# Where the chunk scores of the next head are made in an HGRN stage: behind the input projection, or ahead of the norm

**Trace summary.** How to read it: one execution, slowest core, us unless ns; L and a number is a source line. 1 busy time by engine, 2 the same in 40 slices (tenths; PEclk the granted TensorE clock), 3 DMA queues, 4 the chain that set the end, 5 groups by cost and what they waited for, 6 DMA issues and landing times.

```text
span 4900.9 us, 51632 instructions
## 1 busy us (share of the span) xinstructions
PE 4166.6 (85%) x19300; PEld 2546.4 (52%) x19300; DVE 2542.7 (52%) x6173; ACT 665.6 (14%) x1422; POOL 2252.0 (46%) x2052
## 2 busy tenths in 40 slices
PE   8988998888889888899889888899999875666677
PEld 6866867755446577555456577555546541000001
DVE  3522038777533588655533488654552397454420
ACT  1112011122100111122210111122210010000000
POOL 0000001145665322577665322466664546777765
PEclk9999998889999999999999999999999985666689
DMA  4311434468999866899899865789889978999998
GB/s 166 111 43 50 147 143 158 138 217 275 332 355 383 309 219 212 293 329 349 312 340 378 322 231 205 253 312 320 295 317 357 370 267 301 408 408 405 408 377 346
DMA packets 369527, 1367.51 MB, mean 279 GB/s; under 512 B 41088, under 2 KB 45440, under 8 KB 361856
## 3 DMA queue, kind: packets, MB, share of 16 engines
q0 software_dynamic: 294912, 1073.87, 59.5%
q1 hardware_dynamic: 73216, 286.14, 16.1%
q10 hardware_dynamic: 1152, 4.19, 0.2%
HBM read 1359.85 MB, written 4.19 MB: 278 GB/s over the span
## 4 chain that ended last, share of the span: by engine, by line
PE 50%; DVE 17%; POOL 13%; DMA 10%; issue 7%; ACT 2%; DVEq 0%; PEldq 0%; SPq 0%; PEld 0%; ACTq 0%; POOLq 0%
PE PS L477 49%; DMA ARENA<-in_v,ARENA 9%; POOL ARENA L1645 7%; POOL ARENA L1655 7%; DVE ARENA L1147 3%; ACT ARENA L879 1%; PE PS L784 1%; DVE ARENA L1327 1%; DVE ARENA L1442 1%; DMA ARENA<-in_wout 1%; DVE ARENA L1332 1%; DVE ARENA L1319 1%; DMA ARENA<-in_wc 1%; DVE ARENA L1386 1%; DVE ARENA L1545 1%
## 5 line engine op out<-in xcount | busy, mean ns | idle before, releaser
L477 PE MATMUL PS<-ARENA 128*128 128x256 f32 (+6 forms) x15184 | 3425.0, 461 | 645.6 <-DMA ARENA<-in_v,ARENA 417.5
L477 PEld LDWEIGHTS PS<-ARENA 128*128 128x128 f32 (+2 forms) x15184 | 2044.6, 176 | 1892.9 <-DMA ARENA<-in_v,ARENA 973.5
L1645 POOL DMA_INDIRECT ARENA<-in_u,ARENA x1024 | 1175.7, 1148 | 2195.8 <-DVE ARENA L1147 1161.9
L1147 DVE CUSTOM_DVE_ANT_0 ARENA<-ARENA 128x1024 f32<-128x1024 f32 x1024 | 1224.7, 1219 | 332.4 <-DMA ARENA<-in_u,ARENA 331.6
L1655 POOL DMA_INDIRECT ARENA<-in_v,ARENA x1024 | 1076.1, 1051 | 435.4 <-issue 261.2
L879 ACT ACTIVATE ARENA<-PS 128x256 f32<-128x256 f32 (+5 forms) x610 | 262.1, 443 | 2558.6 <-PE PS L477 2548.5
L1545 DVE TENSOR_REDUCE ARENA<-PS 128x1 f32<-128x144 f32 (+7 forms) x128 | 99.2, 775 | 625.0 <-PE PS L477 624.8
L477 PE MATMUL PS<-ARENA,ckvn 128*128 128x128 f32 (+1 forms) x1536 | 202.8, 281 | 9.8 <-ACT ARENA L1042 9.2
L477 PE MATMUL PS<-krT,ARENA 64*128 64x512 f32 (+3 forms) x448 | 194.1, 513 | 0.0
L477 PE MATMUL PS<-ckvn,ARENA 128*128 128x512 f32 (+2 forms) x512 | 179.4, 471 | 7.0 <-ACT ARENA L879 5.9
L477 PEld LDWEIGHTS PS<-ARENA,ckvn 128*128 128x128 f32 (+1 forms) x1536 | 172.9, 178 | 21.4 <-ACT ARENA L1042 11.5
(11 more groups left out here) (149 smaller groups left out, 1884.3 us busy)
## 6 DMA issues: line engine op xcount, KB each, us to landing
ARENA<-in_whg SPq DMA_DIRECT2D x128, 512.0 KB, 4.8
ARENA<-in_wmix SPq DMA_DIRECT2D x96, 512.0 KB, 6.6
ARENA<-in_wmix SPq DMA_DIRECT2D x32, 1024.0 KB, 5.7
ARENA<-in_wpq SPq DMA_DIRECT2D x64, 512.0 KB, 5.3
ARENA<-in_wh SPq DMA_DIRECT2D x64, 448.0 KB, 4.8
ARENA<-in_u,ARENA POOLq DMA_INDIRECT x1024, 6.5
ARENA<-in_v,ARENA POOLq DMA_INDIRECT x1024, 6.6
ARENA<-in_wc SPq DMA_DIRECT2D x28, 512.0 KB, 7.8
```

The lines of the kernel that those rows point to most:

```text
L477: return pe.matmul(out, lhsT, rhs, start=start, stop=stop, skip_group_check=True)
L1147: dve.tensor_tensor_reduce(UR[slot], UR[slot], HB2[B // NB % 2][:, B % NB, :], 1.0, 0.0, ALU.mult, ALU.add, GA[B % 2][:, k:k + 1]).then_in ...
L1645: pool.indirect_dma_start(UR[n % NU], None, a["u"], bass.IndirectOffsetOnAxis(ap=EIDX2[part % 2][:, B % NB, k:k + 1], axis=0)).then_inc(go ...
```

**Starting point.**

- device time, median of 3 runs (lowest, highest): 4919.69 us (4912.6, 4929.4)
- profiled execution: its own time, its span: 4902.7 us, 4900.9 us
- mean granted TensorE clock: 0.899 of full speed
- TensorE matmul busy: 4166.6 us (85%)
- VectorE busy: 2542.7 us (52%)
- ScalarE busy: 665.6 us (14%)
- GpSimd busy: 2252.0 us (46%)
- chain that ended last, by engine: PE 50%, DVE 17%, POOL 13%, DMA 10%, issue 7%
- one dot product of `u_dot` (L1147), x1024: mean 1219 ns

**Task.**

```python
def hgrn2_branch(q, f_logit, inp, gate, lower_bound, valid, norm_gain):
    ...
    q_dec = qc * jnp.exp(bc)
    k_intra = kc * jnp.exp(-bc)
    k_state = kc * jnp.exp(b_last - bc)
    scores = jnp.where(causal, jnp.einsum('bhnck,bhnsk->bhncs', q_dec, k_intra), 0.0)
    o_intra = jnp.einsum('bhncs,bhnsv->bhncv', scores, ic)
    def step(state, xs):
        qd, ks, iv, dec = xs
        o = jnp.einsum('bhck,bhkv->bhcv', qd, state)
        state = dec[..., None] * state + jnp.einsum('bhck,bhcv->bhkv', ks, iv)
        return state, o
    ...
    o = rms_norm(o, norm_gain.reshape(HG_HEADS, HG_DV)).reshape(B, P, HG_WIDTH)
    return (o * jax.nn.silu(gate.astype(f32))).astype(q.dtype)
```

**Change tried.** M1 and M2 leave the start of `head` and become a function of their own, called for the next head after its keys are turned and before this head's norm matmul. The masks move on VectorE to the place right behind the copy of the turned keys. Since M1 and the norm sum share bank 4, M1 now waits for the square root of the head before this one, and the norm matmul waits until M1's mask has been applied. The first head of each part gets its scores and masks ahead of the loop. No operation is added or taken away.

```diff
-                def head(g, h, following):
+                def within_chunks(g):
                     pe.wait_ge(sem["ki"], g + 1)
                     pe.wait_ge(sem["qd16"], g + 1)
-                    pe.wait_ge(sem["std"], g)
+                    pe.wait_ge(sem["sc"], g)
+                    if g:
+                        pe.wait_ge(sem["std"], g - 1)
                     for b in range(NB):
                         last = mm(bank(4)[:, cols(b)], ki[:, cols(b)], qd16[:, cols(b)], True, True)
                     last.then_inc(sem["M1"], 1)
...
                         last = mm(bank(5)[:, cols(b)], ks16[:, cols(b)], qd16[:, cols(b)], True, True)
                     last.then_inc(sem["M2"], 1)
 
+                def head(g, h, following):
                     pe.wait_ge(sem["sc"], g + 1)
                     pe.wait_ge(sem["isb"], g + 1)
                     pe.wait_ge(sem["y1"], g)
...
                         turn_keys(g + 1)
                     if part:
                         rank_scores(PH * (part - 1) + h)
+                    if following:
+                        within_chunks(g + 1)
                     until(goal(part, "hgrn", (h + 0.9) / HG))
                     pe.wait_ge(sem["sq"], g + 1)
+                    if following:
+                        pe.wait_ge(sem["sA"], g + 2)
                     mm(bank(4), ones, sqh, True, True).then_inc(sem["ms"], 1)
                     if following:
                         all_of(project(g + 1, "I"))
...
                 turn_keys(HG * part)
+                within_chunks(HG * part)
                 for h in range(HG):
...
-                def head(g, h, following):
+                def masks(g):
                     dve.wait_ge(sem["M1"], g + 1)
                     tt(sc, bank(4), C[:, C_MA:C_MA + TOK], ALU.mult).then_inc(sem["sA"], 1)
                     dve.wait_ge(sem["M2"], g + 1)
                     dve.wait_ge(sem["sA"], g + 1)
                     dve.copy_predicated(sc, MB[:], bank(5)).then_inc(sem["sc"], 1)
+
+                def head(g, h, following):
                     dve.wait_ge(sem["D"], g + 1)
...
                         queries(g + 1)
                         turned_keys(g + 1)
+                        masks(g + 1)
                     until(goal(part, "hgrn", (h + 0.9) / HG))
                     rank_on(100)
...
                 turned_keys(HG * part)
+                masks(HG * part)
                 for h in range(HG):
```

**Estimate beforehand.** The prediction took TensorE's wait for VectorE's masks as the bound, merely moved to M1: 4 us lost in part 0 and 4 us gained in parts 1 to 3 sum to about zero, giving 4920 us, between 4898 and 4943.

**Outcome.** New time over old: 0.994, so faster.

Five runs of each, side by side: 4888.15 us (4878.8 to 4898.52) after, 4915.8 us (4905.3 to 4929.4) before. The ratio is 0.994, with a 95% interval from 0.9921 to 0.996. The change made the kernel faster by about 28 us, 0.6%.

A forecast was written before the change was run, and what follows sets the result against it.

The forecast's parts named there:

- forecast of no change: Whole kernel: 4920 us, between 4898 and 4943; chance 0.5 of staying within 0.3%, 0.24 of faster, 0.26 of slower.
- the rival, by which the gain comes from the masks' earlier place on VectorE: Old order with TensorE's wait filled: pairs of late heads stay at 23 to 25 us, time 4910 to 4930; no chance given.
- The wait for the masks turns into a wait in front of M1.: Head's end: TensorE's 91.5 us of mask waits over 32 heads move from before the output matmul to before M1.
- Part 0 loses 0.6 us a head, 4 us in all.: Part 0, key copy's end to output matmul: 4.5 us becomes 5.1, lost in each of 7 heads.
- In parts 1 to 3, dot products leave the path and v matmuls come on it, for 0.2 us gained a head.: 21 heads, key copy to output matmul: mean of 1.3 dot products and half a v pair; 4 us gained in all.
- The sum is about zero.: Whole kernel: part 0's loss of 4 us cancels the 4 us gained in parts 1 to 3; 4920 us.
- The way to a faster kernel: mostly two dot products and no v matmuls, 4896 us.: Parts 1 to 3: 1.3 us gained in 21 heads, less 4; faster by over 0.3% had chance 0.24.

**Why the forecast of no change was wrong: the wait moved, and TensorE's half clock moved with it.**

**Main cause.** The change gains about 25 us because TensorE runs less of the hgrn stages at half clock (1.2 instead of 2.4 GHz), not because there is less work or less waiting. Before, TensorE stood 4 to 5.6 us in most heads of parts 1 to 3, waiting for the masks; in or just behind this wait its granted clock fell, stayed half for mostly 7 to 14 us (by the trace's clock records), and that stretch reached into the first of the eight pairs of chunks, beside which the next head's projections run. After, TensorE stands 3 to 5.8 us ahead of the scores; the half clock lies around the scores, the norm sum and the input projection, for 3 to 7 us, and is over before the first state update, with which the pairs begin. The eight pairs of a head went from 540.1 to 495.8 us in all over the 24 heads of these parts. The time at half clock in the three stages, worked out from their lengths and mean granted clocks as 2 x (1 - clock) x length, was 84 + 56 + 56 = 196 us before (299.7 us at 0.86, 309.9 and 308.9 at 0.91) and 34 + 49 + 42 = 125 us after (280.4 at 0.94, 304.3 at 0.92, 303.3 at 0.93). The stages shrank from 918.5 to 888.0 us.

**What shows it.** Matmuls of constants put into the old kernel's wait, with its order kept, took the three stages from 918.5 to 861.4 us and the kernel to a ratio of 0.993 (0.9904 to 0.9956). The same filling in the changed kernel took them to 858.6 us and a ratio of 0.9898. With the clock up in both, the old and the new order are equal within 3 us there. With the masks alone moved forward on VectorE and TensorE's order kept, the first state update of these 24 heads came 14 us earlier in all, but the pairs took 552.0 us and the three stages 915.9 us. What they win in front of the pairs is given back in the pairs at half clock. So the mechanism is shown by a run that adds work and removes none, and the rival, by which the gain comes from the masks' earlier place on VectorE, falls by a run of its own.

The Trainium skill, "TensorE: Matmul & The Clock Gate", section "HAM oscillation — how this bites in real kernels", says that a wait between bursts of matmuls can throw the array back to half clock each time, so that every burst starts cold. This case's trace agrees: 4.47 us of standing, then 14 records in 5.65 us that take 3.05 us when the wait is filled. The Trainium skill, "TensorE: Matmul & The Clock Gate", section "Terms", puts the penalty at about the throttled time times one minus the clock ratio. By that the filling, which took the half-clock time in the old kernel from 196 to 47 us, would gain 75 us, an estimate. Measured are 57 us. That not all of the slower matmuls lay on the path, as VectorE also bounds parts of these stages, is likely but not shown.

**Point by point.**

- *The wait for the masks turns into a wait in front of M1.* Right. 91.5 us of waits for the masks became about 81 us in front of the scores (7 us stood there before) and 12 us in front of the output matmul.
- *Part 0 loses 0.6 us a head, 4 us in all.* Right in kind, small in size: 0.9 us a head (22.9 to 23.8 us in each of seven), 5.3 us for the stage. M2 and the norm sum had been put at 0.8 us together and took 1.1.
- *In parts 1 to 3, dot products leave the path and v matmuls come on it, for 0.2 us gained a head.* Its own terms don't give that: 1.3 dot products make 5.6 us before, half a pair of v matmuls 5.7 us after, a loss of 0.1 us a head, and the sum would have been about 4927 us. The terms were about right at full clock: with the waits filled in both kernels, the stretch from key copy to first state update sums to 152.6 us over 24 heads in the new order and 154.0 in the old. In the kernels without filling, it got longer, from 167.5 to 181.9 us, since the half clock now falls on the scores and the projection.
- *"The sum is about zero."* This is the step that failed. It added up waits and durations from the places that the change touches and took all that follows as unchanged. The eight pairs of each head, which the diff doesn't touch, went from 540.1 to 495.8 us over 24 heads (24.6 to 20.6 us in head 3 of part 1, granted clock 0.84 to 1.00). That is 44 us gained where the sum had no term; with 14 lost in front of the pairs and 5 in part 0, it gives the 25 us.
- *The way to a faster kernel: mostly two dot products and no v matmuls, 4896 us.* The time came near it for another reason. In head 3 of part 1, the output matmul came 6.9 us after the key copy and not 5.2 us, so as this head ran, this path alone would have made the kernel slower.

The forecast could have had the missing term from the trace of before: the granted clock of 0.86 and 0.91 in three stages, against 0.97 in part 0 with its waits of 0.6 us, and the records behind the output matmul: 14 in 5.66 us in the late head, 10 in 2.19 us in part 0.

**Open.** In parts 2 and 3 the change gained only 5.6 us each, in part 1 19.3. In part 1 the half-clock stretches of the old kernel were longer (10 to 14 us in heads 3 to 6, for about 7 in parts 2 and 3) and in the new one shorter (about 3.5, for 3.5 to 7); why was not settled. Nor is it known why, with the waits filled in both, the whole kernel is 16 us faster in the new order (4863.41 against 4879.72 us) while its hgrn stages are 3 us longer: the difference lies in stages that the change leaves as they were. So of the whole kernel it is not shown that the order itself is worth nothing.

**What to carry to other kernels.**

A wait of TensorE has two prices: its own length, and the slower matmuls behind it. Before a wait is moved, read the granted clock in the stretch behind it, and ask which work will run at half clock at the new place; a projection of 3.7 us in front of which TensorE stands is a cheaper place for it than the head of a long chain of pairs. Where a wait can't be shortened, matmuls nobody reads can be worth their cost: here they gave 44 us without any reordering, and 37 us on top of it.

**What was not expected of the hardware.**

- With VectorE's masks alone moved forward, TensorE stood 2.87 us once in each of seven heads of part 0, where it had stood 0.61 us, and the granted clock of that stage was 0.66 over 264.7 us, not 0.97. The first of these waits came at full clock. From the third head on the clock was half for 27.3 us of each 37.6 us: it fell as the wait ended and was back only behind the eight pairs, which took 21.2 instead of 11.6 us.
- The half clock does not stop with the wait but lies for the most part behind it: in late heads of parts 2 and 3 of the old kernel TensorE stood from about 1 to 5 or 6 us after the key copy, and the half-clock stretch ran mostly from 4 or 5 to 11 or 12 us after it, by the clock records of the trace. In part 1 it began earlier in the wait, 2 to 3 us after the key copy, and ran to 12 to 16 us after it.
